# The last layer's down product by tokens, with the residual in PSUM and the final norm along the rows

## What was changed

In the last layer alone, the down product holds the activations (128 hidden features by 128 tokens) and moves the weights (512 columns), so banks 0 to 3 hold tokens on the partitions. The residual is put into these banks first, by 16 float32 matmuls of `xT` against the identity. The loop over the steps is unrolled there. The last step goes by token block, and the final norm is computed on each block's rows by ScalarE (squares with a sum along the row, root) and VectorE (gain, reciprocal), both scaling one half. The gain comes as 128 equal rows from a new input, loaded by GpSimd's queue.

```diff
+                def x_by_rows():
+                    for b in range(TB):
+                        for k in range(KT):
+                            nc.tensor.matmul(banks[:, 2 * b + k // 4, (k % 4) * P:(k % 4 + 1) * P],
+                                             xT[:, k, b * P:(b + 1) * P], ident, start=(k % 4 == 0), stop=False,
+                                             skip_group_check=True)
+
+                def down_rows(i, b, kk, last):
+                    (wh, wl), (gh, gl) = down_pair(i, kk, last)
+                    for g, w in ((gh, wh), (gh, wl), (gl, wh)):
+                        for half in range(2):
+                            mm = nc.tensor.matmul(banks[:, 2 * b + half, :], g[:, b * P:(b + 1) * P],
+                                                  w[:, half * 512:(half + 1) * 512], start=False,
+                                                  stop=(last and kk == 1), skip_group_check=True)
+                    return mm
+
+                def ffn_down_rows(i, last=False):
+                    pe.wait_ge(ff_ready, i + (f0 + 1))
+                    if last:
+                        for b in range(TB):
+                            for kk in range(2):
+                                mm = down_rows(i, b, kk, last)
+                            mm.then_inc(x_rows_made, 1)
+                        return
+                    for kk in range(2):
+                        for b in range(TB):
+                            mm = down_rows(i, b, kk, last)
+                    mm.then_inc(down_made, 1)
...
-                ffn_down(0, True)
-                with pe.Fori(2, FF_STEPS) as i:
-                    ffn_up(i)
-                    ffn_down(i - 1)
-                ffn_down(FF_STEPS - 1, False, True)
...
+                if l == LAYERS - 1:
+                    x_by_rows()
+                    ffn_down_rows(0)
+                    for i in range(2, FF_STEPS):
+                        ffn_up(i)
+                        ffn_down_rows(i - 1)
+                    ffn_down_rows(FF_STEPS - 1, True)
+                else:
+                    ffn_down(0, True)
+                    with pe.Fori(2, FF_STEPS) as i:
+                        ffn_up(i)
+                        ffn_down(i - 1)
+                    ffn_down(FF_STEPS - 1, False, True)
...
-            square(xT, x_part, 20)
-            act.wait_ge(norm_sums, 9)
-            nc.scalar.activation(rcol, banks[:, 7, 0:TB], ACT.Sqrt, bias=const[:, C_EPS:C_EPS + 1]).then_inc(norm_root, 1)
-            act.wait_ge(scale_ready, 3)
-            for g in range(4):
-                act.wait_ge(out_turned, g + 1)
-                nc.scalar.activation(tok_a[:, g // 2, (g % 2) * 512:(g % 2 + 1) * 512], banks[:, g, :], ACT.Copy,
-                                     scale=rcol[:, g // 2:g // 2 + 1]).then_inc(out_read, 1)
+            nc.scalar.activation(rcol[:, 0:1], const[:, C_EPS:C_EPS + 1], ACT.Sqrt)
+            for b in range(TB):
+                act.wait_ge(x_rows_made, b + 1)
+                for half in range(2):
+                    if half == 1:
+                        act.wait_ge(rows_gained, 2 * b + 1)
+                    nc.scalar.activation(row_squares[:, half * 512:(half + 1) * 512], banks[:, 2 * b + half, :], ACT.Square,
+                                         accum_out=coef[:, 2 * b + half:2 * b + half + 1]).then_inc(rows_squared, 1)
+                act.wait_ge(rows_squared, 2 * b + 2)
+                nc.scalar.activation(coef[:, 2 * b:2 * b + 1], coef[:, 2 * b:2 * b + 1], ACT.Identity,
+                                     bias=const[:, C_EPS:C_EPS + 1], scale=1.0 / D).then_inc(row_mean, 1)
+                act.wait_ge(row_mean, b + 1)
+                nc.scalar.activation(rcol[:, b:b + 1], coef[:, 2 * b + 1:2 * b + 2], ACT.Sqrt,
+                                     bias=coef[:, 2 * b:2 * b + 1], scale=1.0 / D).then_inc(row_root, 1)
+                act.wait_ge(row_inverse, b + 1)
+                act.wait_ge(rows_gained, 2 * b + 2)
+                nc.scalar.activation(tok_a[:, b, 512:D], tok_a[:, b, 512:D], ACT.Copy,
+                                     scale=rcol[:, b:b + 1]).then_inc(out_half, 1)
...
+            pool.wait_ge(wo_made, 4 * LAYERS)
+            pool.dma_start(final_rows, a["final_rows"]).then_inc(final_rows_in, 16)
...
+            dve.wait_ge(final_rows_in, 16)
+            for b in range(TB):
+                dve.wait_ge(x_rows_made, b + 1)
+                for half in (1, 0):
+                    if half == 0:
+                        dve.wait_ge(rows_squared, 2 * b + 1)
+                    cols = slice(half * 512, (half + 1) * 512)
+                    V.tensor_tensor(tok_a[:, b, cols], banks[:, 2 * b + half, :], final_rows[:, cols],
+                                    ALU.mult).then_inc(rows_gained, 1)
+                dve.wait_ge(row_root, b + 1)
+                V.reciprocal(rcol[:, b:b + 1], rcol[:, b:b + 1]).then_inc(row_inverse, 1)
+                dve.wait_ge(rows_gained, 2 * b + 2)
+                dve.wait_ge(row_inverse, b + 1)
+                V.tensor_scalar(tok_a[:, b, 0:512], tok_a[:, b, 0:512], rcol[:, b:b + 1], None, ALU.mult
+                                ).then_inc(out_half, 1)
```

More of the change, by code:

```diff
@@ L300, in build @@
         h2tok = scores
+        final_rows, row_squares = tok_b[:, 0, :], tok_b[:, 1, :]
         peer_acc = hT[:, :, :].rearrange("p (b k) t -> p b (k t)", b=TB)
@@ L363, in build @@
         down_made = sem("down_made")
-        out_turned, out_read, out_stored = sem("out_turned"), sem("out_read"), sem("out_stored")
+        final_rows_in, x_rows_made = sem("final_rows_in"), sem("x_rows_made")
+        rows_squared, rows_gained = sem("rows_squared"), sem("rows_gained")
+        row_mean = sem("row_mean")
+        row_root, row_inverse = sem("row_root"), sem("row_inverse")
+        out_half, out_stored = sem("out_half"), sem("out_stored")
         dve_step, act_pass = sem("dve_step"), sem("act_pass")
@@ L613, in _ @@
             for b in range(TB):
-                sp.wait_ge(out_read, 2 * (b + 1))
+                sp.wait_ge(out_half, 2 * (b + 1))
                 sp.dma_start(out[0, b * P:(b + 1) * P, :], tok_a[:, b, :]).then_inc(out_stored, 16)
@@ L1077, in ffn_up, with down_pair @@
                             norm_sum()
+                def down_pair(i, kk, last):
+                    pe.wait_ge(w_split, ffn_split(l, "down", i, last) + (kk + 1))
+                    weights = (t[:, slots[0 if last else 2], :].rearrange("p (k n) -> p k n", k=2)[:, kk, :]
+                               for t in (whigh, wlow))
+                    return tuple(weights), tuple(t[:, bass.ds(i * 2 + kk, 1), :].rearrange("p a t -> p (a t)")
+                                                 for t in (g_high, g_low))
                 def ffn_down(i, first=False, last=False):
@@ L2235, in _ @@
                 low_next()
+                if l == LAYERS - 1:
+                    break
                 dve.wait_ge(down_made, (l + 1) * FF_STEPS)
@@ L2297 @@
     arrays["c_rows"] = np.ascontiguousarray(np.tile(inputs["c"], (P, 1)))
+    arrays["final_rows"] = np.ascontiguousarray(np.tile(inputs["final_norm_2"].reshape(1, D), (P, 1)))
     arrays["const"] = shape_constants()
```

## The computation

```python
def conv_ffn(h, w_up, conv_w, conv_b, w_down):          # D_FF = 2816
    u = h @ w_up
    up = jnp.pad(u, ((0, 0), (CONV_W - 1, 0), (0, 0)))
    u = conv_b + sum(conv_w[j] * up[:, j:j + S_] for j in range(CONV_W))
    gate, val = jnp.split(u, 2, axis=-1)
    return (jax.nn.silu(gate) * val) @ w_down
...
    for l in range(DEPTH_2):                             # 2 layers
        ...
        x = x + conv_ffn(rmsnorm_2(x, ffn_norm[l]), w_up[l], conv_w[l], conv_b[l], w_down[l])
    return rmsnorm_2(x, final_norm)                      # x / sqrt(mean(x*x) + eps) * g
```

## Baseline

| | |
|---|---|
| time, median of 3 | 1649.19 us (1646.65 to 1656.75) |
| the profiled execution, its own time | 1661.62 us |
| its span in the profile | 1659.8 us |
| TensorE busy over the span | 1451.8 us, 87% |
| VectorE busy | 1077.7 us, 65% |
| ScalarE busy | 772.0 us, 47% |
| mean granted clock of TensorE | 0.957 |

### Profiler output for the unedited kernel

How to read it: one execution, slowest core, us unless ns; L and a number is a source line. 1 busy time by engine, 2 the same in 40 slices (tenths; PEclk the granted TensorE clock), 3 DMA queues, 4 the chain that set the end, 5 groups by cost and what they waited for, 6 DMA issues and landing times.

```text
span 1659.8 us, 22349 instructions
## 1 busy us (share of the span) xinstructions
PE 1451.8 (87%) x8076; PEld 1082.5 (65%) x8076; DVE 1077.7 (65%) x2183; ACT 772.0 (47%) x1641; POOL 287.6 (17%) x292
## 2 busy tenths in 40 slices
PE   7999978699997778777778798899999897999997
PEld 3889977354442223222222498789999786899997
DVE  4768674667666667766765575437777765377774
ACT  3555522344444444444443534535555646355553
POOL 0011101354444434444434000000000000000000
PEclk9999989799999999999999999589999997999997
DMA  9456644999999999999999544024555340245451
GB/s 391 172 200 232 243 163 140 403 427 427 426 427 426 427 427 427 427 427 426 428 426 427 216 148 152 1 77 178 180 182 189 132 153 1 102 178 177 178 182 69
DMA packets 62433, 432.26 MB, mean 260 GB/s; under 512 B 7056, under 2 KB 7568, under 8 KB 12048
## 3 DMA queue, kind: packets, MB, share of 16 engines
q0 software_dynamic: 41472, 285.23, 41.4%
q1 hardware_dynamic: 20160, 145.37, 24.1%
q10 hardware_dynamic: 720, 0.62, 0.1%
HBM read 430.15 MB, written 1.05 MB: 260 GB/s over the span
## 4 chain that ended last, share of the span: by engine, by line
PE 50%; DMA 18%; ACT 7%; DVE 5%; issue 2%; POOL 0%; ACTq 0%; POOLq 0%; DVEq 0%; SPq 0%
PE banks L630 19%; DMA arena<-in_peer_uv,experts 15%; PE banks L985 15%; PE banks L1089 7%; PE banks L834 2%; ACT diag L1378 2%; DVE wlow L1565 2%; PE banks L804 1%; PE banks L662 1%; DMA tok_a<-in_peer_uv,experts 1%; PE banks L684 1%; ACT scores L1244 1%; ACT whigh L1131 1%; PE banks L788 1%; ACT L1370 1%
## 5 line engine op out<-in xcount | busy, mean ns | idle before, releaser
L985 PE MATMUL banks<-arena,diag 128*128 128x512 f32 x824 | 395.4, 612 | 94.5 <-ACT diag L1378 94.5
L985 PEld LDWEIGHTS banks<-arena,diag 128*128 128x128 f32 x824 | 145.2, 190 | 334.8 <-ACT diag L1378 212.7
L2065 DVE CUSTOM_DVE_ANT_0 arena<-arena,scores 128x1024 f32<-128x1024 f32 x206 | 252.6, 1226 | 169.1 <-DMA arena<-in_peer_uv,experts 161.3
L1565 DVE TENSOR_TENSOR wlow<-wring,whigh 128x1024 fp32r<-128x1024 f32 x234 | 275.7, 1220 | 106.2 <-ACT whigh L1131 106.1
L1131 ACT ACTIVATE whigh<-wring 128x1024 fp32r<-128x1024 f32 x234 | 233.9, 1048 | 134.6 <-DMA wring<-in_w_qkv_a 35.4
L1527 POOL DMA_INDIRECT arena<-in_peer_uv,experts x206 | 216.6, 1052 | 360.9 <-PE banks L985 272.0
L630 PE MATMUL banks<-f_high,whigh 128*128 128x256 f32 x720 | 206.6, 287 | 15.4 <-DVE f_low L1601 10.0
L630 PE MATMUL banks<-f_low,whigh 128*128 128x256 f32 x720 | 205.3, 285 | 0.0
L630 PE MATMUL banks<-f_high,wlow 128*128 128x256 f32 x720 | 205.3, 285 | 0.0
L1370 ACT ACTIVATE dots<-dots 128x1 f32<-128x1 f32 x256 | 51.6, 201 | 286.7 <-DVE dots L2065 286.4
L630 PE MATMUL banks<-a_high,whigh 128*128 128x256 f32 x528 | 158.5, 300 | 15.5 <-DVE a_low L1573 12.8
(11 more groups left out here) (250 smaller groups left out, 2490.3 us busy)
## 6 DMA issues: line engine op xcount, KB each, us to landing
wring<-in_w_up SPq DMA_DIRECT2D x44, 1024.0 KB
wring<-in_w_down SPq DMA_DIRECT2D x22, 1024.0 KB
wring<-in_w_in SPq DMA_DIRECT2D x17, 1024.0 KB
wring<-in_w_qkv_a SPq DMA_DIRECT2D x12, 1024.0 KB
arena<-in_w_mod SPq DMA_DIRECT2D x8, 1024.0 KB, 15.8
arena<-in_w_mod_t POOLq DMA_DIRECT2D x16, 512.0 KB, 5.0
hT<-in_w_mod_t POOLq DMA_DIRECT2D x16, 512.0 KB, 4.6
wring<-in_peer_w_q SPq DMA_DIRECT2D x8, 1024.0 KB
```

Of the source, the lines that this page charges most:

```text
L985: mm = nc.tensor.matmul(banks[:, 2 + 2 * b + half, :], diag[:, n % DIAGS, :], ring[n % RING][:, D + half * 512:D + (half + 1) * 512], star ...
L1565: V.tensor_tensor(low, w, high.bitcast(F32), ALU.subtract).then_inc(w_split, 1)
L2065: V.tensor_tensor_reduce(out=ring[n % RING][:, 0:D], in0=ring[n % RING][:, 0:D], in1=h2tok[:, b, :], scale=1.0, scalar=0.0, op0=ALU.mult, ...
```

## Timing with the edit

Change in run time: -0.47%.

| | before | after |
|---|---|---|
| median of 20 runs each | 1657.47 us (1646.65 to 1662.71) | 1648.42 us (1640.58 to 1653.68) |
| ratio, after to before | | 0.9953, 95% interval 0.9938 to 0.9968 |
| span of the profiled execution | 1659.8 us | 1650.2 us |
| matmuls on TensorE | 8076 | 7796 |
| TensorE busy | 1451.8 us | 1446.4 us |

The kernel is 0.5% faster: by the ratio 7.8 us of 1657.5, between 5.3 and 10.3. The median of the kernel before is now 1657.47 us over 20 runs, where its first three gave 1649.19.

What follows compares the result with a forecast made beforehand. TensorE was taken to bound the last feed-forward loop, and a relay of short steps between engines the tail. 1649.2 - 10.7 (tail) - 2.8 (loop) + 3 (residual) = 1638.7; stated 1638.5 us, between 1631 and 1646.

Steps and rivals of the forecast that it cites:

- The forecast of the tail: Behind the last matmul: 17.1 us before shrinks to 6.4 us, block 0 finished and stored under block 1's matmuls; gain 10.7 us.
- The forecast of the loop: Last layer's feed-forward loop: if 13 ns per matmul belong to the instruction, a step saves 0.3 us, nine steps 2.8 us.
- The price of the residual: 16 float32 matmuls come into a busy TensorE, at most 217 ns each, so about 3 us lost.
- The last step's down product: Last product of the loop, 7.38 us with TensorE just out of a wait, stays about the same.
- the 0.2 of the sum: Loop's saving of 2.8 us against about 3 us lost to the residual; the prediction said these two cancel.
- the first number of the sum: Whole kernel before the change: 1649.2 us, from which the gains and losses were counted.
- The way to the other side: Unrolled loop: moving 512 weight columns runs 15% slower per column, 0.9 us in each of eleven steps; ends at 1652 us.

## Review

### Why the prediction missed in its time

**The main cause of the gain** is the tail behind the last matmul: 17.1 us in both profiles of the kernel before, 6.1 and 6.2 in the two of the changed one. The experiments split these 11 us. With the norm along the rows alone, the product left as before, the tail was 11.9 us: 5.2 us come from taking out the 16 norm matmuls (two records each, 6.62 us in all) with the scaling by features, and from turning the rows at full clock. With the whole change but both token blocks released together it was 8.9: 3.0 us more come from having tokens on the partitions and the residual in the banks already, so that additions and turns are gone. The last 2.8 us come from norming block 0 under block 1's matmuls and storing it under block 1's norm.

**The clock has a part in the 17.1 us.** In the kernel before TensorE waited 2.84 us for the additions and the first scaled features, and all its turns and norm matmuls behind that wait ran at granted clock 0.50. With the norm along the rows alone it waited 0.79 us and turned at 1.00. Busy time in a stretch (us long, then busy us and count of TensorE's matmuls, its weight loads, VectorE, ScalarE and GpSimd, then granted clock, DMA share, GB/s), the kernel before, profiled once more, and then the kernel with the new norm alone:

```profile
1643.93:1654.48 10.55, 10.54 (x48) 9.89 (x48) 1.95 (x8) 3.84 (x6) 0.00 (x0) 0.50 0.01 2
```
```profile
1648.80:1650.10 1.30, 1.30 (x10) 1.07 (x10) 0.76 (x2) 0.72 (x3) 0.00 (x0) 1.00 0.00 0
```

and turns of one shape from the timelines of the same two:

```profile
1651.67 2.80 PE L1107 MATMUL banks<-const,cT 128*128 128x128 f32 x12
```
```profile
1648.80 1.31 PE L1147 MATMUL banks<-const,xT 128*128 128x128 f32 x10 [0.16 <-DVE xT L2280]
```

That is 0.23 us a turn against 0.13. If the norm matmuls shrank in the same ratio, the 10.55 us would be 5.9 at full clock, so some 4.6 us of the 17.1 were the price of the low clock. This is an estimate from these rows; no run made the norm matmuls at full clock.

**The forecast of the tail** was 6.4 us, a gain of 10.7; 6.1 and 6.2 were measured. It took block 0 as finished and stored under block 1's matmuls. In fact ScalarE still scaled block 0 for 0.4 us behind the last matmul (1644.47 against 1644.07), and block 1's squares had to wait for it. The hand-overs, put at 0.5 us, came to about 0.1. The two errors cancel, so the closeness of the total is in part luck; the small steps and the store were priced well.

**The forecast of the loop** was that a step saves 0.3 us, since 13 ns of each 120 ns belong to the instruction. It held: 17.28 to 16.98 us, 2.7 us in nine steps. Cutting the matmuls back to 256 columns brought a step's down product from 5.47 back to 5.75 us, so it is the instruction count and not the held operand. The Trainium skill, in "TensorE: Matmul & The Clock Gate", section "Back-to-back issue gap", gives the isolated gap at full clock as columns / 2.4 plus 2.5 ns; an estimate by it is 109 and 216 ns and a saving of 0.06 us a step. The traces here have 120 and 228 ns, so the part that goes with each matmul is about 12 ns in this stream of weight loads and matmuls, and the measurement decides.

**The price of the residual** was put at 3 us for 16 float32 matmuls, at most 217 ns each; it measured 3.58 us, 224 ns each. The bound rested on a misread row: its 16 records of 3.47 us are 8 matmuls of 256 columns, two records each, so one of these takes 434 ns. The residual's 32 records are 16 matmuls of 128 columns, and at 224 ns one takes about half of that. The forecast came as near as it did because half the columns made up for the miscount, which is luck. Against the steps' 2.7 us the residual left a cost of 0.9 us and not the 0.2 of the sum. That a TensorE without idle time makes it cost all of its length was right: moved into the wait ahead of the last step's down product it took 3.57 us as well, but the stretch from the first steps to the end fell by 3.0 us.

**The last step's down product** was said to stay about the same. In the first profile of the changed kernel it did (7.38 to 7.3 us), in the second it was 5.7 us at full clock. The next-to-last down weights, which start the chain of waits ahead of it, landed in 6.18 us in the one and 4.86 in the other. These two parts move the stretch from the first steps to the end by 2.9 us from one execution to the next, and the forecast allowed for neither.

**Where it failed:** the first number of the sum, the time of the kernel before, 1649.2 us. It was the median of three runs that lay between 1646.65 and 1656.75. Over 20 runs the kernel before takes 1657.47 us, and in two later series 1658.10 and 1658.93; its profiled execution, 1661.62 us, lay 5 us above the highest of the three and was a sign that they had come out low. The forecast difference was 10.7 us; the stretch that holds the change, from the end of the second up product to the end of the span, shortened by 8.6 and 11.5 us in two profiles, and the ratio gives 7.8 (5.3 to 10.3) in the first series and 0.73% (0.46 to 0.99), about 12 us (8 to 16), in the second. Set on 1657.5 us the same difference ends at 1646.8, 1.6 us below the measured 1648.42. The range, 1631 to 1646, was laid around a base 8 us too low, and its upper end had no room for that: the base alone scatters by 10 us between single runs. The mean of the two stretches, 10 us, lies within both intervals; closer than that these runs do not fix the size of the change.

**The way to the other side,** that 512 moved columns cost 15% more each on a full TensorE, did not happen: 228 ns for 512 against 240 for twice 256.

### What to carry to other kernels

When the expected gain is half a per cent, forecast the difference, and put the spread of the base into the range of the absolute time: three runs do not fix a median that single runs scatter around by 10 us. Compare such kernels over the stretch that holds the change, from an event that both share to the end, in two profiles each. At the end of a kernel each hand-over, small operation and store counts in full, and TensorE's small work there may run at half clock, so look at the granted clock before pricing it. Count matmuls and not records: here a float32 matmul is two. Work added to a full engine costs its full length; put it where that engine waits.

### What the runs showed of the hardware

The clock in the last step's down product did not follow the length of the wait ahead of it alone. With the old product form it was low at the start behind waits of 2.26, 2.49 and 2.48 us (three profiles). With activations held it was full behind 2.75 and 2.49 us and low behind 4.10 and 3.99 us, so within that form the longer waits have the low clock. The rows are the first matmul with the wait ahead of it, and busy time by engine in a stretch (columns as in the account above; the clock is the third number from the right). The old form, behind 2.49 us:

```profile
1633.80 0.55 PE L1089 MATMUL banks<-g_high,whigh 128*128 128x256 f32 x1 [2.49 <-DVE wlow L1565]
...
1633.80:1636.80 3.00, 3.00 (x14) 3.00 (x15) 0.99 (x1) 0.00 (x0) 0.00 (x0) 0.51 0.00 0
1636.80:1641.00 4.20, 4.20 (x36) 4.08 (x35) 0.00 (x0) 0.00 (x0) 0.00 (x0) 1.00 0.00 0
```

Activations held, 256 columns, behind the same 2.49 us:

```profile
1642.21 0.71 PE L1118 MATMUL banks<-whigh,g_high 128*128 128x256 f32 x4 [2.49 <-DVE wlow L1608]
...
1642.20:1648.00 5.80, 5.79 (x48) 5.78 (x48) 2.71 (x5) 3.30 (x9) 0.00 (x0) 1.00 0.00 0
```

A clock of 0.51 is the lower of the two levels, 1.2 GHz of 2.4. As many matmuls of as many columns, 48 of 256, took 7.30 us in the one and 5.8 in the other, 1.5 us apart. The Trainium skill, in "TensorE: Matmul & The Clock Gate", section "What's actually happening", says that the activity monitor's window runs freely, so that the moment of a change depends on where the work falls in it; the two outcomes behind one length of wait agree with that. Whether the form of the product has a part in it is open with three and four profiles.

A busy TensorE can also stay at the lower level. In the kernel before, the turns and norm matmuls behind the last additions kept it busy 10.54 of 10.55 us at a granted clock of 0.50 throughout, in both profiles, where the down product just ahead had come back to 1.00 after 3 us.

The same load of 1 MB, the next-to-last down weights, took 4.67, 4.84 and three times 4.86 us in the chain, but 6.18 and 6.10 us in two other executions. A difference shows in the DMA queues between start and landing. Both slow executions have one packet of instructions there, and so has one of the fast ones (4.86 us); the other four have none, among them all three of the old loop. This is the row of the first slow one, 1615.9 to 1622.1 us (packets, MB, share of 16 engines):

```profile
q8 instruction: 1, 0.02, 0.9%
```

So no landing was slow without the fetch, but one was fast with it. Every profile of the unrolled loop has such a fetch during this load or little more than 1 us behind it, and no profile of the old loop has one there. Whether it is what delays the load is open, and with it whether the change itself costs these 1.3 us in some executions.
